# An earlier start for the zero fill of the expert slots in a two-layer trunk

## The edit

The two DMAs of the zero fill wait for the last copy of the turned keys instead of for 48 of the 64 attention units. Nothing else is changed; the order of GpSimd's instructions stays.

```diff
                 for i, at in enumerate((qt, kt)):
                     pool.dma_start(at[QD:QD + NT, :, :], masks[i].rearrange("r (o c) -> r o c", o=1)
                                    .to_broadcast([NT, HEADS, T])).then_inc(S["pool_in"], 16)
-                pool.wait_ge(S["pv_done"], 3 * 2 * HEADS)
+                pool.wait_ge(S["kt_ev"], 2 * NT)
                 pool.dma_start(xslots[l], zrow[0].partition_broadcast(SLOTS)).then_inc(S["zero_in"], 16)
                 pool.dma_start(yrows, zrow[0, 0:D].partition_broadcast(T)).then_inc(S["zero_in"], 16)
                 pool.wait_ge(S["pv_done"], NT * 2 * HEADS)
```

## The program it belongs to

```python
for l in range(DEPTH):
    h = rmsnorm(x, norm_mix[l])
    z = h @ w_in[l]
    ...
    oa = swa_sink_attention(...)          # branch A
    ob = mla_attention(qn, qr, kn, kr, vb)  # branch B
    gates = jax.nn.sigmoid(h @ w_gate[l] + b_gate[l])
    ga, gb = gates[..., :D], gates[..., D:]
    mix = ga * (oa @ w_oa[l]) + gb * (ob @ w_ob[l])
    x = x + mix @ w_out[l]
    h = rmsnorm(x, norm_ffn[l])
    x = x + hierarchical_moe(h, w_group[l], b_group[l], w_er[l], b_er[l], w1[l], w3[l], w2[l])
return rmsnorm(x, norm_final)

# in hierarchical_moe:
xbuf = jnp.zeros((cap, D), x.dtype).at[dest].set(xt[tok_s])
```

## The kernel as it stood

| what | value |
|---|---|
| median of three runs | 1981.4 us (1981.24 to 1982.45) |
| the profiled execution: its own time | 1982.45 us |
| its span | 1980.5 us |
| TensorE busy | 1927.3 us (97%) |
| VectorE busy | 1422.9 us (72%) |
| ScalarE busy | 1207.2 us (61%) |
| GpSimd busy | 157.5 us (8%) |
| mean granted TensorE clock | 0.99 of full speed |
| chain of waits that ended last | TensorE 95%, VectorE 3%, ScalarE 1% |

### Its profile

One profiled execution on the slowest core, in us unless ns is written; L12 is line 12 of the kernel. 1 busy time (PEld: TensorE's weight loads), 2 busy tenths in 40 slices (PEclk: granted clock), 3 DMA queues, 4 the chain that ended last, 5 costly groups with the idle time before them and its releaser, 6 DMA issues.

```text
span 1980.5 us, 27018 instructions
## 1 busy us (share of the span) xinstructions
PE 1927.3 (97%) x9252; PEld 1579.5 (80%) x9252; DVE 1422.9 (72%) x1818; ACT 1207.2 (61%) x1516; POOL 157.5 (8%) x169
## 2 busy tenths in 40 slices
PE   9999999999999999999899999998999999999997
PEld 7977777788888888888688777787788888888886
DVE  5454444578989899989734544454788998898897
ACT  5455434347777777777544454333577777777775
POOL 1000000120110011010000000001301100110100
PEclk9999999999999999999999999999999999999999
DMA  5121193479999999999611222834899999999992
GB/s 182 57 65 45 55 222 113 181 276 389 385 374 369 381 385 363 375 390 372 224 55 41 64 65 66 217 108 159 307 386 381 379 370 375 382 372 373 379 382 107
DMA packets 158791, 503.54 MB, mean 254 GB/s; under 512 B 22410, under 2 KB 38794, under 8 KB 158704
## 3 DMA queue, kind: packets, MB, share of 16 engines
q1 hardware_dynamic: 146192, 459.70, 63.0%
q0 software_dynamic: 12512, 42.69, 7.3%
HBM read 490.18 MB, written 32.79 MB: 264 GB/s over the span
## 4 chain that ended last, share of the span: by engine, by line
PE 95%; DVE 3%; ACT 1%; issue 1%; DVEq 0%; SPq 0%; POOL 0%; ACTq 0%; POOLq 0%
PE ps L1591 27%; PE ps L1593 27%; PE ps L1592 26%; PE ps L1818 3%; PE ps L1749 2%; PE ps L1754 2%; PE ps L1804 2%; PE ps L1948 1%; DVE wl L1080 1%; PE ps L1909 1%; PE ps L1863 1%; PE ps L1637 1%; PE ps L1921 1%; PE ps L1779 0%; PE ps L1854 0%
## 5 line engine op out<-in xcount | busy, mean ns | idle before, releaser
L1080 DVE TENSOR_TENSOR wl<-raw,wh 128x2048 fp32r<-128x2048 f32 (+1 forms) x402 | 908.1, 2279 | 179.4 <-ACT wh L701 176.4
L701 ACT ACTIVATE wh<-raw 128x2048 fp32r<-128x2048 f32 (+1 forms) x406 | 753.9, 1883 | 76.6 <-PE ps L1593 68.2
L1591 PE MATMUL ps<-wh,xgh 128*128 128x512 f32 x1024 | 414.1, 404 | 0.0
L1593 PE MATMUL ps<-wh,xgl 128*128 128x512 f32 x1024 | 402.6, 393 | 0.0
L1592 PE MATMUL ps<-wl,xgh 128*128 128x512 f32 x1024 | 400.3, 391 | 0.0
L1593 PEld LDWEIGHTS ps<-wh,xgl 128*128 128x128 f32 x1024 | 192.1, 188 | 43.8
L1592 PEld LDWEIGHTS ps<-wl,xgh 128*128 128x128 f32 x1024 | 192.8, 188 | 37.8
L1591 PEld LDWEIGHTS ps<-wh,xgh 128*128 128x128 f32 x1024 | 192.4, 188 | 37.8 <-issue 0.5
L1591 PE MATMUL ps<-wh,hth 128*128 128x512 f32 x512 | 200.7, 392 | 2.0 <-DVE htl L1135 2.0
L1593 PE MATMUL ps<-wh,htl 128*128 128x512 f32 x512 | 200.9, 392 | 0.0
L1592 PE MATMUL ps<-wl,hth 128*128 128x512 f32 x512 | 200.3, 391 | 0.0
(11 more groups left out here) (309 smaller groups left out, 2628.2 us busy)
## 6 DMA issues: line engine op xcount, KB each, us to landing
raw<-in_w SPq DMA_DIRECT2D x512, 512.0 KB, 6.2
raw<-in_w SPq DMA_DIRECT2D x128, 1024.0 KB
raw<-in_w_gate SPq DMA_DIRECT2D x16, 1024.0 KB
xslots<-zrow POOLq DMA_DIRECT2D x2, 6240.0 KB, 36.2
raw<-in_w_out SPq DMA_DIRECT2D x8, 1024.0 KB
xg<-xslots POOLq DMA_DIRECT2D x14, 520.0 KB, 7.0
raw<-in_w_in SPq DMA_DIRECT2D x8, 800.0 KB
raw<-in_w_oa SPq DMA_DIRECT2D x4, 1024.0 KB
```

The source lines that it names most:

```text
L701: return nc.scalar.activation(dst, src, ACT.Copy)
L1080: return V.tensor_tensor(dst, src, hi.bitcast(F32), ALU.subtract)
L1591: MM(dst, lh, rh, start=first, stop=False)
L1593: return MM(dst, ll, rh, start=False, stop=last)
```

## Timing with the edit

The kernel now needs 1.3% more time.

| what | before | after |
|---|---|---|
| median | 1981.3 us | 2006.96 us (2006.46 to 2009.79) |
| span of the profiled execution | 1980.5 us | 2006.4 us |
| TensorE busy | 1927.3 us | 1937.6 us |
| mean granted TensorE clock | 0.99 | 0.983 |

The ratio after to before is 1.0131, with a 95% interval of 1.0113 to 1.0149. The kernel became slower by 25.6 us. The direction was forecast; the size forecast, 10 us, was too small, and the time lies outside the range of 1980.5 to 2003 us.

What follows compares the result with a forecast made beforehand. TensorE was taken to bound the attention stage. No gain and a loss of 5 us in each of two layers took 1981.4 us to about 1991 us; the forecast was 1990 us, range 1980.5 to 2003 us.

Steps and rivals of the forecast that it cites:

- the fill lies on no path: Zero fill beside attention: its waiter, the scatter of routed rows, comes past 400 us, so moving it gains zero.
- served in turns of packets: DMA queues in attention: fill and gate load alternate by packets, the load getting 48 packets per us, 1024 packets in 21 us.
- the landing 23 us after the issue: Gate load issued at 135.3 us: 21 us for packets plus 1 to 2 us of latency, landing near 158 us.
- ScalarE 4 to 5 us late: Attention: the gate load lands 4 to 5 us after ScalarE wants it at 153.78 us, holding back the exponentials and TensorE.
- about 1 us of slack: Attention, each layer: about 1 us taken off the loss, leaving 5 us per layer.
- the low clock behind the gap: TensorE after its short gap in attention: clock 0.72 over 6 us, 1.7 us lost.
- The way to no loss: Gate load gets bytes, not packets, in turn: lands in 7 to 14 us, time stays 1981.4 us; chance of same time 0.30.

## Review

### Why the direction was right and the size was not

The main cause: in each layer the early zero fill meets a gate load that ScalarE needs within 18.5 us of its issue, and the DMA engines take turns between the two by packets. The load's 1024 packets of 1 KB then need 28.8 us (28.4 us in the second layer) and come late; ScalarE waits 10.2 and 9.8 us, TensorE idles 7.7 and 7.4 us, and its clock halves on top. With the fill left early and the gate loads read in packets of 4 KB instead, as many bytes (but with the weights in wrong places, so that the values are others), the kernel took 1980.61 us, 0.9995 of the kernel before (0.9985 to 1.0005); with the same loads and the late fill it took 1980.36 us. No loss is left within the interval, so the 25.6 us hang on the packets of the gate loads.

- The prediction said that the fill lies on no path and that moving it gains nothing. Right: with the fill started at 40 of 64 attention units, ahead of the 48 of the kernel before but behind the last gate load, the time was 0.9994 of before (0.998 to 1.0007).
- It said that the gate load would be served in turns of packets with the fill, and that its 1 KB packets would make it late. Right. The loads of 4 KB packets, just told, came in time. When the fill's rows were cut into quarters, which left the number of its packets and made each take 2.8 times as long (131.2 us for the fill against 46.7 us), the same load took 83.5 us against 28.8 us, 2.9 times. The Trainium skill, page "DMA: Bandwidth & Descriptors", section "Queues, rings and completion order", states that an engine goes round its queues at packet granularity; these runs agree, with the numbers just given. The section "SWDGE vs HWDGE vs iDMA" of the same page of the Trainium skill calls a packet, which may hold several descriptors, the boundary at which an engine switches; the count of 12512 packets on the fill's queue, unchanged by the cut, fits that.
- It put the landing 23 us after the issue: 21 us for the packets and 1 to 2 us of latency. This step failed: the load landed after 28.8 and 28.4 us, for the wait ahead of its packets was sized too small. After the change the rate of the DMA engines stays at the fill's own 200 GB/s for some 6 to 8 us behind the load's issue in the first layer and rises only then. With 2048 rows of the fill on 16 engines a packet takes 46.7 / 128 = 0.365 us; 64 packets of the load for each engine are then 64 turns, 23 us, and with the wait ahead an estimated 29 to 31 us, less what the load gained at its end, where the fill was done first. With the fill started at 12 of 64 attention units it ran on past the landing, and the load took 33 us.
- That the running fill makes this wait is shown by one w_oa load, issued at 244.0 us in two kernels. In the kernel before, 1.1 us ahead of the fill, the total was 393 GB/s within 4 us; with the fill started at 40 of 64 attention units, 22.6 us ahead of the load, it stayed at 191 to 206 GB/s until 250 us. The prediction read the turns off the first of these, which had no fill ahead of it; the second w_oa load of the kernel before, issued at 270.3 us into the running fill, showed the lag (about 8 us). That the load stands behind packets of the fill that were already taken up is argued: no run shows that queue itself.
- It put ScalarE 4 to 5 us late. Measured 10.2 and 9.8 us, which is the 28.8 and 28.4 us to landing less 18.5 us of room. From this it took off about 1 us of slack before TensorE stops; that was sized too small as well, as TensorE idled 7.7 and 7.4 us, 2.5 and 2.4 us less than ScalarE waited.
- It priced the low clock behind the gap at 1.7 us for a layer, from a gap of about 2 us at the end of the attention. Behind gaps of 7 to 8 us the clock was 0.50 for over 4 us and 0.74 or lower for 4 us more: 3.0 and 3.8 us. So a layer cost 10.7 and 11.2 us and not 5, and two layers 21.9 of the 25.9 us between the traces.
- The way to no loss that it named, a load that gets its bytes in turn, did not come: it would have landed within 14 us.
- Of the remaining 4.0 us between the two traces, 3.5 us are pieces of lower clock and an earlier 1.0 us ahead of where the change acts. The dip of the clock at 120 to 124 us of the first layer came with the early fill: it fell to 0.57 to 0.64 in all three traces with the fill issued there and stayed at 1.00 in all four with a later fill. In the second layer the kernel before has such a dip without the fill (0.58 over 4 us, 0.63 after the change). The early fill with loads of 4 KB packets has the dip too and no loss in its time, so its price is small; these are single executions, and its cause stays open.

### What to carry to other kernels

A transfer that nobody waits for can still set the time of a load beside it: here a load with packets of 1 KB paid about one packet of the fill for each of its own. Before moving a bulk transfer, list the loads that will be issued while it runs, count their packets, multiply by the time of one packet of the bulk transfer, add what is already queued ahead, and compare with the room between issue and first use. Here a place without such loads, 24 us ahead of the old one, cost nothing, and neither did loads of 4 KB rows.

### What the hardware showed unexpectedly

- A 1 MB load issued into a running fill of 200 GB/s brought the rate of the DMA engines up only after 6 to 8 us, and then, with packets of 1 KB, by no more than 25 to 38 GB/s; the same load alone is done in 4 to 5 us. Loads of 4 KB packets, w_gate's and w_oa's, show such a lag as well: 6 to 8 us in the first layer, and 6 to 10 us in the second.
- Cutting the rows of a DRAM-to-DRAM fill into quarters left the number of its packets at 12512 in the profile and made the fill 2.8 times as long (131.2 against 46.7 us to landing).
